# Expert weights read during routing, and the order of two ScalarE copies in a mixture-of-experts stage

### What is the reference?

```python
def hierarchical_moe(h, wg, bg, we, be, w1, w3, w2):
    ...
    dest = pstart[s_eid] + (jnp.arange(a, dtype=jnp.int32) - start[s_eid])
    ...
    buf_tok = jnp.zeros((p,), jnp.int32).at[dest].set(s_tok)
    ...
    def expert_block(args):
        toks, e = args
        xb = xf[toks]
        return (jax.nn.silu(xb @ w1[e]) * (xb @ w3[e])) @ w2[e]

    yb = lax.map(expert_block, (buf_tok.reshape(nb, EXPERT_BLOCK), blk_eid))
    y = jnp.zeros((n, d), h.dtype).at[buf_tok].add(yb.reshape(p, d) * buf_gate[:, None].astype(h.dtype))
```

### Which lines change?

The slots `wa` and `wb` are allocated around both phases. SyncE issues the loads of experts 0 to 3 in the routing phase, just after the write of zeros to the table, and that phase ends only after they have landed. The loop of loads in the expert phase starts at its second round, and TensorE counts the first round in at the start. In ScalarE's step, the copy of the turned product of block t comes ahead of the silu of block t+1.

```diff
-def dispatch(nc, c, table):
+def dispatch(nc, c, table, w13, w2):
...
+        weights_in = ph.sem("weights_in")
...
             sp.dma_start(table.rearrange("(p b) a -> p (b a)", b=NB), zero[:, :]).then_inc(zero_in, 16)
+            for p in range(SLOTS):
+                sp.dma_start(c.wa[:, p, :, :], w13[p]).then_inc(weights_in, 16)
+                sp.dma_start(c.wb[:, p, :, :], w2[p]).then_inc(weights_in, 16)
             sp.wait_ge(scattered, 16 * 2 * NT)
...
             sp.wait_ge(loaded, 16)
+            sp.wait_ge(weights_in, 2 * SLOTS * 16)
...
-        wa, wb = ph.sb("wa", [P, SLOTS, KD, 2 * DE]), ph.sb("wb", [P, SLOTS, KE, D])
+        wa, wb = c.wa, c.wb
...
-            with sp.Fori(0, N_EXP // SLOTS) as i:
+            with sp.Fori(1, N_EXP // SLOTS) as i:
...
-                pe.sem_inc(wa_in[n], 16)
-                pe.sem_inc(wb_in[n], 16)
+
+                pe.sem_inc(wa_in[n], 32)
+                pe.sem_inc(wb_in[n], 32)
...
                 p = n % 2
+                copy_prod(t, p)
                 silu(t + 1, 1 - p)
-                copy_prod(t, p)
                 copy_x(t + 2, p)
...
-        dispatch(nc, c, table)
-        experts(nc, c, h2_dram.rearrange("t p d -> (t p) d"), a["w13"], a["w2"], y_dram)
+        with nc.sbuf_tensor("wa", [P, SLOTS, KD, 2 * DE], F32) as c.wa, nc.sbuf_tensor("wb", [P, SLOTS, DE // P, D], F32) as c.wb:
+            dispatch(nc, c, table, a["w13"], a["w2"])
+            experts(nc, c, h2_dram.rearrange("t p d -> (t p) d"), a["w13"], a["w2"], y_dram)
```

### What does the profiler show before the change?

How to read it: one execution, slowest core, us unless ns; L and a number is a source line. 1 busy time by engine, 2 the same in 40 slices (tenths; PEclk the granted TensorE clock), 3 DMA queues, 4 the chain that set the end, 5 groups by cost and what they waited for, 6 DMA issues and landing times. The chain is left out here.

```text
span 3925.3 us, 44925 instructions
## 1 busy us (share of the span) xinstructions
PE 3374.3 (86%) x15740; PEld 2548.4 (65%) x15741; DVE 1375.5 (35%) x2186; ACT 988.0 (25%) x1685; POOL 600.5 (15%) x489
## 2 busy tenths in 40 slices
PE   5999999999999985888887799997889469999980
PEld 4777888888888863666666688886678334444430
DVE  7445540700704403233333266665222301111116
ACT  3554211111111114144443033333022111111113
POOL 3101110101111100200001311111422220000004
PEclk8999999999999997899989899998999679999995
DMA  2111122121121221301101311121333155797528
GB/s 103 53 52 66 69 78 78 45 90 59 65 83 52 85 93 43 139 1 43 43 11 43 96 47 51 48 60 50 110 114 121 40 231 204 279 345 281 190 113 353
DMA packets 124767, 404.77 MB, mean 103 GB/s; under 512 B 12000, under 2 KB 61168, under 8 KB 102544
## 3 DMA queue, kind: packets, MB, share of 16 engines
q1 hardware_dynamic: 97488, 308.21, 22.7%
q0 software_dynamic: 17952, 61.53, 4.2%
q10 hardware_dynamic: 9216, 33.56, 2.1%
HBM read 284.99 MB, written 118.28 MB: 103 GB/s over the span
## 5 line engine op out<-in xcount | busy, mean ns | idle before, releaser
L180 PE MATMUL front_pp<-h_hi,front_w_hi 128*128 128x512 f32 (+1 forms) x1920 | 754.3, 393 | 27.7 <-POOL h_lo L502 27.7
L181 PE MATMUL front_pp<-h_lo,front_w_hi 128*128 128x512 f32 (+1 forms) x1920 | 750.2, 391 | 0.0
L182 PE MATMUL front_pp<-h_hi,front_w_lo 128*128 128x512 f32 (+1 forms) x1920 | 749.9, 391 | 0.0
L180 PEld LDWEIGHTS front_pp<-h_hi,front_w_hi 128*128 128x128 f32 (+1 forms) x1920 | 361.3, 188 | 107.5 <-POOL h_lo L502 20.4
L181 PEld LDWEIGHTS front_pp<-h_lo,front_w_hi 128*128 128x128 f32 (+1 forms) x1920 | 361.3, 188 | 78.2 <-issue 1.9
L182 PEld LDWEIGHTS front_pp<-h_hi,front_w_lo 128*128 128x128 f32 (+1 forms) x1920 | 361.1, 188 | 77.1
L1846 PE MATMUL moe_pu<-moe_wa,moe_xT 128*128 x832 | 368.4, 596 | 4.8 <-issue 3.0
L506 POOL TENSOR_TENSOR front_w_lo<-front_raw,front_w_hi 128x1024 fp32r<-128x1024 f32 x61 | 169.1, 2771 | 1163.7 <-ACT front_w_hi L397 1163.7
L601 DVE SCALAR_TENSOR_TENSOR front_work<-front_work,front_taps 128x2048 f32<-128x2048 f32 x120 | 314.5, 2621 | 4.3
L1846 PEld LDWEIGHTS moe_pu<-moe_wa,moe_xT 128*128 128x128 f32 x832 | 158.8, 191 | 205.5 <-issue 205.5
L476 ACT ACTIVATE front_work<-front_pp 128x512 f32<-128x512 f32 x160 | 95.8, 599 | 733.9 <-PE front_pp L182 733.9
(11 more groups left out here) (303 smaller groups left out, 4629.4 us busy)
## 6 DMA issues: line engine op xcount, KB each, us to landing
moe_wa<-in_w_dram SPq DMA_DIRECT2D x32, 2048.0 KB, 10.8
wide<-front_work SPq DMA_DIRECT2D x44, 1024.0 KB, 6.2
moe_wb<-in_w_dram SPq DMA_DIRECT2D x32, 1024.0 KB, 7.8
front_raw<-in_w_blocks_dram SPq DMA_DIRECT2D x61, 512.0 KB, 4.1
y_blocks<-moe_y ACTq DMA_DIRECT2D x52, 512.0 KB, 6.1
merge_gate<-wide SPq DMA_DIRECT2D x24, 1024.0 KB, 5.0
kept<-front_work SPq DMA_DIRECT2D x12, 1024.0 KB, 6.2
fox_staged<-wide SPq DMA_DIRECT2D x12, 1024.0 KB, 6.8
```

Source lines behind the costliest of these rows:

```text
L180: eng.matmul(out, w_hi(k), x_hi(k), start=(k == 0), stop=False)
L181: eng.matmul(out, w_hi(k), x_lo(k), start=False, stop=False)
L182: last = eng.matmul(out, w_lo(k), x_hi(k), start=False, stop=(k == n - 1))
```

### What were the times without the change?

| what | value |
|---|---|
| median of three runs | 3926.93 us |
| the profiled execution / its span | 3926.93 us / 3925.3 us |
| PE, DVE, ACT busy over the span | 86%, 35%, 25% |
| DMA moved at 3100 to 3120 us (routing) | 0 GB/s |
| DMA moved at 3160 to 3180 us and 3180 to 3200 us | 360 and 419 GB/s |
| DMA moved at 3460 to 3500 us (steady expert blocks) | 342 GB/s |
| granted TensorE clock, 3080 to 3180 us | 0.50 |
| PE busy at 3300 to 3340 us | 38.53 of 40 us |
| stores of expert blocks (y_blocks) | 52 |

### What did the forecast say?

TensorE, with hardly any wait but the first gather, was taken to set the time; 5.5 us at the head plus 3.5 us over 50 steps made 9 us less, 3918 us, between 3912 and 3924 us in 8 of 10 cases.

### Did it help?

About level: a run takes 0.22% less time than it did.

The kernel after takes 3916.78 us (median of ten runs, 3914.02 to 3919.9 us) against 3926.88 us (median of ten runs) for the kernel before: a ratio of 0.9978, 95% interval 0.9969 to 0.9986. That is 10.1 us less by the medians, and between 5.5 and 12.2 us by the interval. The profiled execution took 3919.9 us, its span is 3918.3 us, 7.0 us less than the profiled span before. The profiled execution of the kernel after is the slowest of its ten, 3.1 us above their median; that of the kernel before, 3926.93 us, lies at its median.

The account below looks back on a forecast made before the run.

Parts of the forecast that it names:

- two gains: Head of the expert phase, 5.5 us from a quiet first gather; steady steps, 3.5 us from an earlier copy; sum 9 us.
- The gather would take about 4 us with quiet queues: Head of expert phase: without competing weight loads, first gather takes 4 us instead of 9.6, starting the first turn 5.5 us earlier.
- All that follows on TensorE would move with the head: Expert phase: TensorE has hardly any other wait, so everything after the first turn starts some 5.5 us earlier too.
- The weight loads would be free in routing: Routing: 12 MB at about 420 GB/s takes 30 us, to some 3117 us, before the 3156 us read-back; the wait costs nothing.
- The way to a slower kernel: Routing: weight burst delays zero write, scatters or instruction fetching; serial chain grows 20 us, end 3938 us; slower had chance 0.07.
- The copy of the turned product would start 0.07 us earlier: Steady steps: first in ScalarE's line, the copy starts about 0.07 us earlier and down with it, 3.5 us over 50 steps.
- Down waits for TensorE's register instructions behind the wait for the copy, not behind the turn of x: Steady block: register instructions behind the copy wait explain down's 0.89 us lag; if queued behind x's turn, the swap brings nothing.

### Why was the prediction right, and where its sizes were off?

The forecast was 3918 us, 9 us less, from two gains; measured were 3916.78 us, 10.1 us less (5.5 to 12.2 us by the interval). The main cause of the result is the first gather of rows in the expert phase, which no longer shares the DMA engines with 12 MB of expert weights: TensorE waits 4.37 us from its issue instead of 9.57 us. The second cause is the copy of the turned product, 0.06 us earlier in each of 50 steps, with down following it.

- *The gather would take about 4 us with quiet queues, and the head would gain 5.5 us.* It took 4.37 us, a gain of 5.2 us. The 4 us were a value chosen between 2.1 and 5.5 us, rows of other conditions, so the mechanism was reasoned and the near hit of the size was in part luck. With the early loads put in alone, the gather took 4.59 us and the kernel 5.7 us less than before; with only the first expert's weights loaded early, and 9 MB still moving beside the gather, it took 9.12 us, and hardly any of the head's gain was left. A rule that would give this is in the Trainium skill, page "DMA: Bandwidth & Descriptors", section "Queues, rings and completion order": a DMA engine serves the queue rows that hold work in turn, a packet at a time. The trace agrees in so far as the gather, on GpSimd's queue, was slow with weights on SyncE's queue (9.57 us) and quick without (4.37 us). The same page of the Trainium skill, section "Anatomy of one DMA — SWDGE (gpsimd) path", fits about 2.0 us plus the bytes at 436 GB/s; for this gather of 512 KB that is an estimate of 3.2 us, and the measured time from its issue to its use is 1.2 us more.

- *All that follows on TensorE would move with the head.* Nearly: from the table's read-back to the first down there were 35.98 us instead of 41.08 us, 5.1 us less, and the first down came 4.8 us earlier (3192.5 against 3197.3 us). In between, the first product with w1 and w3 took 10.17 us instead of 9.72 us. TensorE had been idle for 65 to 70 us before the turn ahead of it; the granted clock was 0.50 of full speed when this product started, the lower of its two levels (1.2 and 2.4 GHz), and rose to 1.00 while it ran. At full clock the same 16 matmuls took 7.03 us. The 0.45 us cannot be put down to the change: with the early loads alone this product took 8.80 us.

- *The weight loads would be free in routing, done by about 3117 us.* They were done by 3120 us, and routing took 69.54 us against 69.48 us. The way to a slower kernel, a burst that stretches routing's serial chain, did not show, although the scatters issued up to 3121 us landed in 3.2 us in the median instead of 2.1 us: GpSimd issues them some 1.26 us apart in either trace, before the one ahead has landed.

- *The copy of the turned product would start 0.07 us earlier, down with it, for 3.5 us over 50 steps.* The copy's start fell from 0.48 to 0.42 us behind the start of its transposes, and down's from 1.75 to 1.70 us. This term was mis-sized: the time from the first down to the last fell by 2.6 us, and by 3.0 us with the swap put in alone. The difference of the two lies mostly in the first four steps (from the first such copy to the fifth 48.76 us with both changes, 48.42 us with the swap alone); its cause is open.

- *Down waits for TensorE's register instructions behind the wait for the copy, not behind the turn of x.* This was a reading of one distance, and it held. Already the trace of before bears it out: in a last step, which has no turn of x, down (3817.34 us) still starts 1.30 us after the copy (3816.04 us). With the work on the slot (register instructions and waits for weights) moved ahead of the wait, down started 0.67 us after the copy instead of 1.28 us and the kernel took 3885.97 us. So the swap moved the right edge, but by a twentieth of a microsecond, where the same gap held 0.6 us.

In the two profiled executions the way from the table's read-back to the first down is 5.1 us shorter, the way from the first down to the last 2.6 us, and all the rest 0.7 us longer; the spans differ by 7.0 us. The medians differ by 10.1 us, and the interval holds both. The profiled execution of the kernel after is the slowest of its ten, 3.1 us above their median, and that of the kernel before lies at its median; in which stretch the other executions are shorter is not shown. Both sizes in the forecast were above what the traces show, so that its 9 us lies so near the 10.1 us of the medians is in part luck.

### What carries over to other kernels?

At the head of a phase, ask what shares the DMA engines with the one small transfer that everything waits for: moving 12 MB of loads into a stretch where the engines are idle was worth 5 us, though TensorE had been waiting for the gathered rows and not for the weights. Where an engine starts a constant time after what it waited for, in this kernel 0.88 to 0.92 us after the copy's end in 50 of 52 steps, look for instructions written behind the wait that do not need it; moving them ahead was worth 31 us here, some ten times what the traces show for making the awaited copy earlier (2.6 to 3.0 us). A gap labelled "issue" in the profile can be such a place.

One larger gap is in both kernels, and no run here touches it. Near the end of the expert phase ScalarE issues 12 stores of zero blocks in a row, 13.08 us from 3768.21 us on in the kernel after; the next copy of the turned product starts only at 3781.62 us, and TensorE stands idle for 7.80 us before the down that needs it. In the kernel before the stores take 13.06 us and the idle time is 8.06 us. What it would bring to place these stores elsewhere is not shown.

### What did the runs show of the hardware?

TensorE's work to find the slot of down's weights (register arithmetic and four waits for weights) cost about 0.6 us of each step when it stood behind the wait for the copied product, and nothing that the trace shows in these 400 us when that line was moved ahead of the wait: PE, with the modelled ends of its matmuls, was busy 384.85 of 400 us in the kernel after, and 400.00 of 400 us with the line moved, at a granted clock of 1.00 in both. Rows of the kernel after, then of the kernel with the line moved, busy time from 3300 to 3700 us (length, then busy us and count of PE, PEld, DVE, ACT and POOL, the granted clock, DMA share, GB/s):

```profile
3300.00:3700.00 400.00, 384.85 (x1125) 186.11 (x1124) 56.54 (x99) 61.17 (x132) 37.97 (x66) 1.00 0.77 278
```

```profile
3300.00:3700.00 400.00, 400.00 (x1187) 196.37 (x1186) 59.55 (x105) 64.52 (x140) 40.12 (x70) 1.00 0.78 282
```

The idle time that a trace puts before a matmul (0.44 us) can be less than what a better order gives (0.61 us): the modelled end of the transposes before it can lie later than the start of the next matmul. With the line moved, down starts 0.87 us after the first of eight transposes whose merged row is 1.04 us long.
